# A sixteenth room for expert weights, rows of x normalised in place of dead data, aligned operands, and one block for the second half

## The edit

- `third`, one more unit of room, is placed beside `spare`. Expert 1's gate pieces 2 and 3 lie in `extra` and `third`; its pieces 4 to 7 and its first down unit take the rooms 2, 3, 4, 5 and 8, and `second_landed` counts them in pairs. Piece 2 is issued at granule n_gran - 16 of the mixer's stream, piece 3 at the last granule, once the granules of `ya1` are used.
- The loads of experts 1 and 2 are in another order: expert 2's pieces 0, 1 and 6 go out ahead of the last three down units of expert 1, and its piece 7 behind its other gate and up pieces.
- `xn` loses its own tile. The rows of tokens 128 to 255 are written over `xs`, and those of tokens 0 to 127 over x's second half, once TensorE has added that half to the running sums (`opened`). Small router tiles lie in `rows` and `wr`. The idle matmuls read a landed weight piece instead of x.
- The mixer's `chi`, `clo` and `yalo` lie under the rooms, the padding tiles are resized, and small tiles are gathered in one of 16 floats, so that operands begin at multiples of 256 bytes.
- The four parts of the second network share one block (`m.block`); their semaphores belong to `m.net`, in all four functions as the diff shows it for one.

```diff
@@ -358,6 +358,7 @@
         fabs = early(P, T * 2 * A_HEADS)
         fexp = early(P, T * 2 * A_HEADS)
         logf = early(P, T, 2, A_HEADS)
+        sb("yalo_rest", [P, (2 * 5 + 4) * SEQ - SLOT])
         fcum = sb("fcum", [P, A_HEADS, 2, T])
         ir = sb("ir", [P, T, 2, A_HEADS])
 
@@ -366,8 +367,7 @@
         ckv = flat[:, T * C_QR:T * (C_QR + N_CKV)].rearrange("p (t n) -> p t n", t=T)
         cstat, crstd = sb("cstat", [P, 4]), sb("crstd", [P, 4])
         csum = sb("csum", [P, 4])
-        sb("chi_edge", [P, 8])
-        chi, clo = sb("chi", [P, 5, SEQ], F32R), sb("clo", [P, 5, SEQ], F32R)
+        chi, clo = m.mix_chi, m.mix_clo
         o_gate = early(P, T, A_W)
         qtok, ktok, vtok = early(P, T, A_W), early(P, T, A_W), early(P, T, A_W)
         scale_q, scale_gt = sb("scale_q", [P, T]), sb("scale_gt", [P, T])
@@ -385,9 +385,8 @@
         krope, krr = sb("krope", [P, 4, T, 16]), sb("krr", [P, T, C_ROPE])
         qk_gain = sb("qk_gain", [P, 1])
 
-        sb("yalo_edge", [P, 8])
         yhi = {"a": m.mix_yahi, "b": xhi[:, 4:DC, :], "c": chi}
-        ylo = {"a": sb("yalo", [P, 4, SEQ], F32R), "b": xlo[:, 4:DC, :], "c": clo}
+        ylo = {"a": m.mix_yalo, "b": xlo[:, 4:DC, :], "c": clo}
 
         smat, amatT = decay, qkT
         mx, den, mstat = sb("mx", [P, 4]), sb("den", [P, 4]), sb("mstat", [P, 4, 4])
@@ -571,6 +570,11 @@
                     sp.dma_start(m.rows[:, :], I["v_rows"]).then_inc(rows_in, 16)
                     sp.dma_start(sel[:, :, :], I["c_sel"]).then_inc(rows_in, 16)
                     sp.dma_start(m.wr[:, :, :], I["w_router"][0].rearrange("(k p) n -> p k n", p=P)).then_inc(m.wr_in, 16)
+                if g == n_gran - 16:
+                    load_second(sp, m, I, 2)
+                if g == n_gran - 1:
+                    sp.wait_ge(st.used, last_gran("ya1") + 1)
+                    load_second(sp, m, I, 3)
                 if g in EARLY_AT:
                     if g == EARLY_AT[0]:
                         sp.wait_ge(yalo, A_HEADS)
@@ -590,7 +594,6 @@
             load_expert(sp, m, I, 0, RING + 2)
             sp.wait_ge(*st.lows[max(g for g in range(n_gran) if g % st.slots >= st.slots // 2)])
             load_expert(sp, m, I, 0, RING + 3)
-            load_second(sp, m, I, 2)
             sp.wait_ge(st.used, n_gran)
             load_down(sp, m, I, 0, 1)
             for i in range(2):
@@ -1330,9 +1333,10 @@
 HOME = {NGU - 2: NGU - 1, NGU - 1: NGU, NGU: NGU - 2}
 SPARE, SPARES = NGU + P // CAP, 2
 EXTRA = SPARE + SPARES
-ROOMS1 = {0: SPARE, 1: SPARE + 1, 2: EXTRA, 3: 2, 4: 3, 5: 4, 6: 5, 7: 7}
-SECOND = (0, 0, 1, 2, 3, 3, 4, 4)
-FREED1 = {3: 1, 4: 2, 5: 5, 6: 6, 7: 7}
+THIRD = EXTRA + 1
+ROOMS1 = {0: SPARE, 1: SPARE + 1, 2: EXTRA, 3: THIRD, 4: 2, 5: 3, 6: 4, 7: 5, NGU: 8}
+SECOND = (0, 0, 1, 1, 2, 2, 3, 3, 4)
+FREED1 = {4: 1, 5: 2, 6: 5, 7: 6, NGU: 8}
 LOGIT, AFF, RANK = 0, 6, 7
 WARM = 3
 
@@ -1340,6 +1344,8 @@
 def expert_unit(m, u):
     if u == EXTRA:
         return m.extra[:, :]
+    if u == THIRD:
+        return m.third[:, :]
     if u >= SPARE:
         return m.spare[:, (u - SPARE) * SLOT:(u - SPARE + 1) * SLOT]
     if u < RING:
@@ -1355,7 +1361,7 @@
 
 def load_second(sp, m, I, i):
 
-    w = I["w_e_gate"] if i < 4 else I["w_e_up"]
+    w = I["w_e_gate"] if i < 4 else I["w_e_up"] if i < NGU else I["w_e_down"]
     r = (i % 4) * SLOT
     src = w[0, 1, :, :].rearrange("(p k) n -> p (k n)", p=P)[:, r:r + SLOT]
     sp.dma_start(expert_unit(m, ROOMS1[i]), src).then_inc(m.second_landed[SECOND[i]], 16)
@@ -1378,9 +1384,9 @@
     sp.dma_start(room[:, u * SLOT:(u + 2) * SLOT], src).then_inc(m.e_landed[i], 16)
 
 
-def down_rows(m, o, last=False):
+def down_rows(m, o, u=HOME[NGU]):
     if o < FB:
-        return expert_unit(m, NGU if last else HOME[NGU])[:, o * D:(o + 1) * D]
+        return expert_unit(m, u)[:, o * D:(o + 1) * D]
     return m.e_ring[:, (o - FB) * D:(o - FB + 1) * D]
 
 
@@ -1429,16 +1435,19 @@
         FIRST = (AFF, UP)
 
         LAST = N_EXP - 1
-        xn = sb("xn", [P, DC, T, P])
         late = m.rows[:, 0:CAP]
-        smx, ssum = sb("smx", [P, 2, T]), sb("ssum", [P, 2, T])
-        aff = sb("aff", [P, T, N_EXP])
+        small = m.rows[:, CAP:]
+        aff = small[:, 0:T * N_EXP].rearrange("p (t e) -> p t e", t=T)
+        smx, ssum = (small[:, 64 + 2 * T * i:64 + 2 * T * (i + 1)].rearrange("p (a t) -> p a t", t=T) for i in range(2))
         work, sel, rank = (m.xs[0:N_EXP, 1, i * SEQ:(i + 1) * SEQ] for i in range(3))
         one = const(m, "ones")[0:N_EXP, 0:1].to_broadcast([N_EXP, SEQ])
-        top8 = sb("top8", [N_EXP, CAP // 8, 8])
-        rank0, hot0 = sb("rank0", [P, T]), sb("hot0", [P, T, CAP])
+        top8 = small[0:N_EXP, 32:64].rearrange("p (r n) -> p r n", r=CAP // 8)
+        rank0 = small[:, 96:96 + T]
+        hot0 = m.wr[:, :, :].rearrange("p k n -> p (k n)")[:, 0:T * CAP].rearrange("p (t c) -> p t c", t=T)
+        idle = expert_unit(m, 0)[:, 0:BANK]
         hot = sb("hot", [P, T, N_EXP, CAP])
-        hotg = m.xs[:, 0, :].rearrange("p (t e c) -> p t e c", t=T, e=N_EXP)
+        hotg = m.x[:, 0, :].rearrange("p (t e c) -> p t e c", t=T, e=N_EXP)
+        xn = [x.rearrange("p (c s) -> p c s", c=DC) for x in (m.x[:, 1, :], m.xs[:, 0, :])]
 
         at = CONSTS["causal"][0]
         xgs = m.consts[:, at:at + DC * CAP].rearrange("p (k c) -> p k c", k=DC)
@@ -1448,7 +1457,7 @@
         smx_ready, exp_ready, aff_ready, affT_ps, rank_ready, rank_ps, hot0_ready, gather_ps, hot_ready, hotg_ready, xn_ready = (
             sem(s) for s in ("smx_ready", "exp_ready", "aff_ready", "affT_ps", "rank_ready", "rank_ps", "hot0_ready", "gather_ps",
                              "hot_ready", "hotg_ready", "xn_ready"))
-        dve_step = sem("e_dve_step")
+        dve_step, opened = sem("e_dve_step"), sem("opened")
 
         used, xgs_ready, hotgs_ready, g_ps, gs_ready, sg_ready, h_ready, hT_ready, y0_ps, y_act, y_dve, scattered = (
             sem(s) for s in ("e_used", "xgs_ready", "hotgs_ready", "g_ps", "gs_ready", "sg_ready", "h_ready", "hT_ready",
@@ -1476,15 +1485,19 @@
                     load_pair(sp, m, I, e, i)
 
             sp.sem_clear(m.mixer_sems)
-            for i in range(3, NGU):
+            for i in range(RING, NGU + 1):
                 sp.wait_ge(used, FREED1[i])
                 load_second(sp, m, I, i)
-            for i in range(NGU, NS):
-                load(1, i)
-            for i in PAIRS:
-                last_in_rooms = {0: 1, 2: 4, 4: 6, 6: 7}[i]
+            sp.wait_ge(used, RING)
+            load_pair(sp, m, I, 2, 0)
+            sp.wait_ge(used, 7)
+            load_expert(sp, m, I, 2, 6)
+            load(1, NGU + 1)
+            for i, last_in_rooms in ((2, 5), (RING, 7)):
                 sp.wait_ge(used, NS + last_in_rooms + 1)
                 load_pair(sp, m, I, 2, i)
+            sp.wait_ge(used, NS + NGU + 1)
+            load_expert(sp, m, I, 2, 7)
             for i in range(NGU, NS):
                 load(2, i)
             with sp.Fori(3, LAST) as e:
@@ -1506,8 +1519,11 @@
                 ins = act.activation(aff[:, t, :], ps[:, LOGIT, t * N_EXP:(t + 1) * N_EXP], ACT.Exp,
                                      bias=smx[:, 1, t:t + 1], scale=m.rstd[:, t:t + 1], accum_out=ssum[:, 0, t:t + 1])
             ins.then_inc(exp_ready, 1)
-            for t in range(T):
-                act.activation(xn[:, :, t, :], by_rows(m.x[:, t, :]), ACT.Copy, scale=m.rstd[:, t:t + 1]).then_inc(xn_ready, 1)
+            for t in (1, 0):
+                if t == 0:
+                    act.wait_ge(opened, 1)
+                    act.wait_ge(xn_ready, 1)
+                act.activation(xn[t], by_rows(m.x[:, t, :]), ACT.Copy, scale=m.rstd[:, t:t + 1]).then_inc(xn_ready, 1)
 
             def hidden(e):
                 act.wait_ge(used, e * NS + 4)
@@ -1529,27 +1545,29 @@
         @block.tensor
         def _(pe):
             def start_sum(t, h):
-                pe.matmul(ps[:, ACC[2 * t + h], :], m.ident, m.x[:, t, h * BANK:(h + 1) * BANK], start=True, stop=True)
+                return pe.matmul(ps[:, ACC[2 * t + h], :], m.ident, m.x[:, t, h * BANK:(h + 1) * BANK], start=True, stop=True)
 
             start_sum(1, 0)
             pe.wait_ge(aff_ready, T)
             for t in range(T):
                 mm = pe.transpose(ps[0:N_EXP, AFF, t * P:(t + 1) * P], aff[:, t, :], m.ident)
             mm.then_inc(affT_ps, 1)
-            for t, h in ((1, 1), (0, 0), (0, 1)):
-                start_sum(t, h)
+            start_sum(1, 1).then_inc(opened, 1)
+            start_sum(0, 0)
+            start_sum(0, 1)
+            pe.wait_ge(m.e_landed[0], 16)
             for h in range(WARM):
-                pe.matmul(ps[:, GATE, :], m.ident, m.x[:, 0, 0:BANK], start=True, stop=True)
+                pe.matmul(ps[:, GATE, :], m.ident, idle, start=True, stop=True)
             pe.wait_ge(rank_ready, 1)
             for t in range(T):
```

(63 more changed lines are left out.)

## What the kernel has to compute

```python
def first_block(x, ...):                       # DEPTH = 1
    x = x + _mixer(x, ...)                     # mLSTM, convolution and attention branches
    return x + _expert_choice_ffn(x, ...)

def _expert_choice_ffn(x, norm_g, w_router, w_e_gate, w_e_up, w_e_down):
    xn = _rmsnorm(x, norm_g)
    aff = softmax(xn @ w_router)               # 256 tokens x 16 experts
    gate, idx = top_k(swapaxes(aff, 1, 2), 32) # each expert takes its 32 best tokens
    xg = xn[bidx, idx]
    h = silu(xg @ w_e_gate) * (xg @ w_e_up)    # 1024 x 1536, twice, for each expert
    yo = (h @ w_e_down) * gate                 # 1536 x 1024
    return zeros.at[bidx, idx].add(yo)

def second_block(x, ...):                      # DEPTH_2 = 2
    x = x + gmlp_mixer(rms_norm(x), ...);      x = x + swiglu(rms_norm(x), ...)
    x = x + diff_attention(rms_norm(x), ...);  x = x + swiglu(rms_norm(x), ...)
    return rms_norm(x)
```

## The kernel as it stood

| what | before |
|---|---|
| median time | 1524.47 us |
| profiled execution | 1523.07 us, span 1521.2 us |
| TensorE matmul busy | 1352.1 us (89% of the span) |
| VectorE, ScalarE, GpSimd busy | 525.7, 481.6, 197.2 us |
| moved by DMA | 446.84 MB, mean 294 GB/s |
| mixer, router start | 0 to about 273 us |
| expert stage | about 290 to 945 us |
| second network | about 945 us to the end |

### Its profile

One profiled execution on the slowest core, in us unless ns is written; L12 is line 12 of the kernel. 1 busy time (PEld: TensorE's weight loads), 2 busy tenths in 40 slices (PEclk: granted clock), 3 DMA queues, 4 the chain that ended last, 5 costly groups with the idle time before them and its releaser, 6 DMA issues. The chain is left out here.

```text
span 1521.2 us, 18642 instructions
## 1 busy us (share of the span) xinstructions
PE 1352.1 (89%) x7528; PEld 891.9 (59%) x7528; DVE 525.7 (35%) x904; ACT 481.6 (32%) x740; POOL 197.2 (13%) x128
## 2 busy tenths in 40 slices
PE   9999999997777687777777778999999999999998
PEld 7888888542322232323222323888888877688886
DVE  5997867400000000000000001744333516653334
ACT  6766653300000000000000001545344557554443
POOL 0020000000000000000000000352223172122221
PEclk9999999988888878878888889999999999999999
DMA  8664359999999999999999999846655463365640
GB/s 254 195 178 125 111 201 405 399 414 431 433 431 433 431 435 432 433 432 434 435 428 434 433 431 421 298 138 195 196 189 193 158 210 112 99 206 187 199 152 28
DMA packets 111538, 446.84 MB, mean 294 GB/s; under 512 B 7928, under 2 KB 60536, under 8 KB 97920
## 3 DMA queue, kind: packets, MB, share of 16 engines
q1 hardware_dynamic: 110912, 445.46, 75.8%
q10 hardware_dynamic: 576, 0.71, 0.2%
HBM read 445.10 MB, written 1.05 MB: 293 GB/s over the span
## 5 line engine op out<-in xcount | busy, mean ns | idle before, releaser
L1594 PE MATMUL ps<-sb_ring,sb_consts 128*32 128x384 f32 x1520 | 164.1, 584 | 77.2 <-DMA sb_ring<-w_e_up 54.7
L170 PE MATMUL ps<-net_whi,sb_xhi 128*128 128x512 f32 x480 | 190.2, 396 | 1.4 <-PEq L2044 0.5
L172 PE MATMUL ps<-net_whi,sb_xlo 128*128 128x512 f32 x480 | 187.1, 390 | 0.0
L171 PE MATMUL ps<-net_wlo,sb_xhi 128*128 128x512 f32 x480 | 187.0, 390 | 0.0
L1594 PEld LDWEIGHTS ps<-sb_ring,sb_consts 128*32 128x32 f32 x1520 | 51.6, 126 | 184.6 <-issue 87.9
L2089 ACT ACTIVATE net_whi<-sb_ring 128x2048 fp32r<-128x2048 f32 x64 | 122.3, 1914 | 62.7 <-PE ps L172 55.8
L1690 DVE TENSOR_TENSOR sb_sg<-ps,sb_sg 128x384 f32<-128x384 f32 x16 | 8.9, 558 | 378.1 <-PE ps L1594 378.1
L2102 DVE TENSOR_TENSOR net_wlo<-sb_ring,net_whi 128x2048 fp32r<-128x2048 f32 x46 | 107.3, 2332 | 58.9 <-ACT net_whi L2089 58.9
L1614 PE MATMUL ps<-sb_e_ring,sb_hT 128*32 128x512 f32 x540 | 98.6, 726 | 26.3 <-DMA sb_e_ring<-w_e_down 26.3
L2102 POOL TENSOR_TENSOR net_wlo<-sb_ring,net_whi 128x2048 fp32r<-128x2048 f32 x18 | 83.7, 4651 | 214.6 <-ACT net_whi L2089 214.6
L170 PE MATMUL ps<-mix_whi,mix_xhi 128*128 128x512 f32 (+2 forms) x272 | 108.3, 398 | 1.8 <-DVE mix_wlo L1030 1.8
(11 more groups left out here) (382 smaller groups left out, 1992.5 us busy)
## 6 DMA issues: line engine op xcount, KB each, us to landing
sb_ring<-w_e_gate SPq DMA_DIRECT2D x28, 3072.0 KB, 38.9
sb_e_ring<-w_e_down SPq DMA_DIRECT2D x15, 4608.0 KB, 36.3
sb_ring<-ffn_w_gu SPq DMA_DIRECT2D x88, 512.0 KB, 4.6
sb_ring<-w_e_up SPq DMA_DIRECT2D x14, 3072.0 KB, 38.8
sb_mid<-w_e_up SPq DMA_DIRECT2D x13, 3072.0 KB, 39.1
sb_ring<-w_e_down SPq DMA_DIRECT2D x15, 1536.0 KB, 33.0
sb_ring<-ffn_w_down SPq DMA_DIRECT2D x22, 1024.0 KB, 4.9
sb_mid<-w_in SPq DMA_DIRECT2D x40, 512.0 KB, 3.7
```

The source lines that it names most:

```text
L170: pe.matmul(out, hi, whi, start=start, stop=False)
L171: pe.matmul(out, hi, wlo, start=False, stop=False)
L172: return pe.matmul(out, lo, whi, start=False, stop=stop)
L1594: mm = pe.matmul(ps[j * CAP:(j + 1) * CAP, GATE if i < 4 else UP, 0:FJ], xgs[:, k, :], rows[:, q * E_FF + j * FJ:q * E_FF + (j + 1) * FJ], ...
```

## Expected

The prediction took the transfers as the bound from about 225 us to the last expert's weights; 3.6 + 1.4 + 0.5 = 5.5 us less gave 1519.0 us, between 1513.5 and 1523.5 us.

## Timing with the edit

New time over old: 0.9944, so faster.

The changed kernel takes 1515.26 us (median of 6 executions, 1513.9 to 1516.05) beside 1524.43 us for the kernel before on the same chip: ratio 0.9944, 95% interval 0.9934 to 0.9953, so 8.5 us less (7.2 to 10.1; the two medians themselves lie 9.2 us apart). The profiled execution took 1514.82 us, its span is 1513.0 us. TensorE's matmuls are busy for 1350.6 us (1352.1 before), and 446.85 MB are moved (446.84): the same work, with less waiting.

A forecast was written before the change was run, and what follows sets the result against it.

The forecast's parts named there:

- the ends of blocks: Second half, on TensorE at full clock: one block removes three waits of 0.5, 0.5 and 0.4 us, 1.4 us.
- A byte moved ahead of 225 us shortens the stage: Transfers bound from about 225 us, so one 1.57 MB unit sent near 200 us, where the queue is lightly used, saves time.
- its last clause on the room: After the hold from 272.9 to 290.6 us, the next piece is fifth instead of fourth; one unit of lead stays for good.
- The stage's term, 3.6 us: Expert stage: one unit of 1.57 MB at 433 GB/s, carried ahead, makes it 3.6 us shorter.
- the strongest way to a slower time: Expert 1's last down rows queue behind three units (11 us); if rooms free late, about 1528 us; slower overall 0.07.
- a guess of 0.5: Second half: half a microsecond more from what the other engines prepare earlier once the blocks are one.
- The row-wise normalisation and the alignment, counted as zero: Both act where the transfers or the chain of ranks set the pace, so 0 us.

## Afterwards

### Why the prediction was right in direction and too small

What was measured: 1515.26 us, 8.5 us less (ratio 0.9944, 0.9934 to 0.9953). The forecast was 1519.0 us, 5.5 us less, between 1513.5 and 1523.5. Faster was right and the time lies in the range; but the terms for the expert stage and for the ends of blocks were both too small, and the reason given for the larger one is wrong. That the time still fell in the range owes something to the range's width of 10 us.

**The main cause.** The transfers set the time of the expert stage, at 432 GB/s from 330 to 900 us in both kernels. Ahead of that the queue of the kernel before is held three times for over 10 us because no room is free: it issues nothing from 261.8 to 272.5 us, from 273.8 to 290.6 us and from 300.9 to 311.5 us. The last of these, until TensorE has used expert 0's down rows:

```profile
300.59 0.33 SPq L1361 DMA_DIRECT2D sb_mid<-w_e_up  x1
311.52 0.33 SPq L1395 DMA_DIRECT2D sb_ring<-w_e_down  x1
```

The transfers run at 405 GB/s from 276 to 310 us there and at 386 from 310 to 324. The sixteenth room lets the queue hand over one unit (1.57 MB of expert weights) more ahead of these holds, and the new order puts three units of expert 2 into the queue ahead of the last one. So the transfers reach 325 us with 2.4 MB more behind them, and the whole stage ends earlier. How far the transfers are ahead of the kernel before, in MB, by windows of one trace each:

| kernel | at 225 us | at 276 | at 306 | at 325 |
|---|---|---|---|---|
| changed | 2.0 | 2.1 | 1.6 | 2.4 |
| changed, the unit issued late | 0.1 | 0.9 | 1.4 | 2.2 |
| before, the unit issued early, no room | 1.6 | 0.0 | 0.0 | -0.3 |
| changed, loads in the old order | 1.9 | 1.7 | 1.8 | 0.7 |

Of the 2.4 MB some 0.4 come from an earlier start of this execution. The other 2.0 MB are 4.6 us at 433 GB/s, and side by side TensorE gains 4.9 us between the experts' first matmuls and the last expert's pieces.

With everything in place but the second network's single block the kernel took 1517.49 us, 5.8 us less than before (3.7 to 7.9); the single block brings the rest, 2.7 us by these times and 2.2 us by the traces. What the room and the order of loads bring, alone and together:

| sixteenth room | new order of loads | less than before, us |
|---|---|---|
| no | no | 0 |
| no | yes (two units ahead) | 1.4 (0 to 2.7) |
| yes | no | 2.4 (1.1 to 3.8) |
| yes | yes | 5.8 (3.7 to 7.9) |
| yes | yes, and one block | 8.5 (7.2 to 10.1) |

The second and third rows were measured on another chip, each against the kernel before on that chip. The rows with the room also hold the row-wise normalisation and the alignment.

**"A byte moved ahead of 225 us shortens the stage": wrong.** With the unit issued early and no room the kernel took 1524.22 us, no gain (ratio 1.0004); the queue ran dry at the mixer's end instead, 217 GB/s against 391 from 268 to 276 us. With the room and the unit issued late it took 1515.35 us, all of the gain. Nor does the changed kernel carry more at the mixer's end than before: 363 GB/s against 391 from 268 to 276 us. Its unit is in by then, where the kernel with the late issue carries part of it there, at 460 GB/s. An idle stretch of the queue ahead of a hold can be used, but what counts is how many bytes can be taken in up to the last hold, and rooms set that. The prediction had this in its last clause on the room (behind the hold the next piece "is the fifth instead of the fourth", which keeps one unit of lead); it then gave the credit to the idle stretch.

**The stage's term, 3.6 us, was mis-sized: 5.8 us by the times (3.7 to 7.9), 4.9 us by the traces.** One unit at 433 GB/s is 3.6 us, and I stopped there. The prediction said that the queue is held once, from 272.9 to 290.6 us, and did not look past that. Behind it lies the hold from 301 to 311.5 us shown above, and the transfers fall to 372 GB/s from 310 to 318 us. The changed kernel holds 442 GB/s there, because three units of expert 2 are issued ahead of the down rows. Without that order the unit of lead would not have lasted either: with the order undone it shrank from 1.8 to 0.7 MB between 306 and 325 us.

**The new order was taken for a risk: it is worth 4.2 us.** The prediction named it as the strongest way to a slower time, since expert 1's last down rows queue behind three units, 11 us. Their delay costs nothing: TensorE uses them between 334 and 342 us, and from 328 to 345 us it waits for no transfer. The order is what keeps the queue supplied: with the order undone and all else kept the kernel took 1519.31 us, 4.3 us less than before (2.6 to 5.9) instead of 8.5 (7.2 to 10.1), nothing was issued from 301 to 314 us, and from 310 to 318 us the transfers fell from 442 to 229 GB/s, 1.7 MB or 3.9 us. On the kernel before, without the room and with two units ahead, the order brought 1.4 us (0 to 2.7).

**The single block, 1.4 us and a guess of 0.5: 2.2 us by the traces, 2.7 by the times.** The right mechanism, a little too small. Read off as waits the three joints are 0.5, 0.5 and 0.4 us. Read off as the time from one matmul's start to the next, against a kernel without them, they are 0.75, 0.76 and 0.71 us, 2.2 us in all; with four blocks put back alone the kernel lost 2.7 us, in executions that spread over 5.2 us. A wait listed between two matmuls begins where the one before is drawn to end, and matmuls are drawn 0.39 us long while they start every 0.23 us. The Trainium skill, page "Perfetto Trace Analysis", section "Summary: the profiler window per engine type", says that the end of a TensorE instruction in a profile is an estimate. The traces here agree: the drawn wait at the first joint is 0.47 us, the lost time 0.7.

**The row-wise normalisation and the alignment, counted as zero: right as far as the traces show, and not tried by themselves.** The experts' gate and up matmuls take 580 ns on average beside 584, those of the second network 396 beside 396 ns (L170), and the mixer takes TensorE 256.8 to 257.0 us from 13 us on in the five traces with the new layout beside 257.0 to 257.1 in the three with the old. From the router's matmuls at the mixer's end to the experts' first gathering, the stretch in which the rows of x are normalised, it takes 10.85 us in the new way (changed kernel, old order of loads) and 10.87 in the old (the kernel before), both with a granted clock of 1.00 from 275 to 287 us. Whether the new way makes a lower clock there more likely stays open.

**What one pair of traces misleads about.** Of the 8.2 us between the two spans, 1.1 us arise in the first 13 us, and 0.75 us are lost again between the mixer's end and the experts' first matmuls, where the changed kernel's granted clock was 0.86 and before's 1.00. The first is no part of the change; whether the second is stays open, as the clock dips there in four of the five traces with the new arrangement and in one of the three with the old. The granted clock at the start, before, changed, and changed with the unit issued late:

```profile
0.00:12.00 12.00, 8.61 (x27) 5.50 (x28) 3.71 (x9) 5.22 (x10) 0.19 (x4) 0.86 0.86 291
```

```profile
0.00:12.00 12.00, 8.36 (x32) 5.06 (x32) 4.55 (x10) 6.32 (x13) 0.19 (x4) 1.00 0.87 296
```

```profile
0.00:12.00 12.00, 8.61 (x27) 5.63 (x28) 4.75 (x10) 5.76 (x11) 0.19 (x4) 0.88 0.86 295
```

The third begins as the second does by its program and has the first's clock, so this is the execution and not the change; its median, 1515.35 us, is that of the changed kernel all the same. The Trainium skill, page "TensorE: Matmul & The Clock Gate", section "What's actually happening", says that how many of a kernel's first matmuls run at the lower clock varies between runs of the same kernel. The traces here fit that: two kernels whose programs are the same up to there were granted 1.00 and 0.88.

What stays open: whether room and order bring more together than one by one. Alone they add up to 3.8 us, together they bring 5.8; the intervals allow for no such surplus as well as for 2 us that only the pair brings.

### What to carry to other kernels

Where a stream of weights is the bound, list every stretch in which the queue issues nothing, up to the point from which it is never held again, and give each its hole in GB/s; a new room pays its size at the bandwidth only if every later hold can use the lead, and the order behind the room must offer it something to load. Putting loads of the next user ahead of rows whose room is still in use cost nothing here, as those rows were in when they were needed. Price the joint of two blocks by the pitch from matmul start to matmul start, not by the wait that is listed.

### What was not expected of the hardware

The clock that TensorE is granted between the mixer's end and the first expert's pieces differs from trace to trace, and a stretch that it lengthens holds the transfers back. From the router's matmuls at the mixer's end to the experts' first gathering, the eight traces show, by the granted clock of TensorE from 275 to 287 us (where 0.50 is its lower level, 1.2 GHz, and 1.00 its upper):

| granted clock | kernels | us |
|---|---|---|
| 1.00 | before; the unit issued early; changed, loads in the old order | 10.87, 10.86, 10.85 |
| 0.86 | changed; the unit issued late; old order and four blocks; four blocks | 11.61, 11.50, 12.16, 12.26 |
| 0.72 | before with the new order | 13.48 |

The changed kernel and the one with four blocks put back are the same program up to the second network. With four blocks put back the granted clock was 0.51 from 290 to 296 us, against 1.00 in the changed kernel, and TensorE used its first piece 2.2 us later, of which 0.6 us were there at the mixer's end already. The transfers behind it carried 291 GB/s in those 6 us against 375, were 0.9 MB ahead of before at 325 us instead of 2.4, and the last expert came 3.7 us later (925.9 against 922.1 us). That is as much as the unit of room is worth. That the clock alone did this is my reading of one pair of traces, and no run here sets the clock by itself; but the executions of the kernel with four blocks spread from 1515.88 to 1521.11 us, and so one or a few of them can mislead on an effect of this size.
